# Spreading the factors of the norms with matmuls whose stationary operand is one column read for all columns

**Profile.** How to read it: one execution, slowest core, us unless ns; L and a number is a source line. 1 busy time by engine, 2 the same in 40 slices (tenths; PEclk the granted TensorE clock), 3 DMA queues, 4 the chain that set the end, 5 groups by cost and what they waited for, 6 DMA issues and landing times.

```text
span 2939.6 us, 40486 instructions
## 1 busy us (share of the span) xinstructions
PE 2798.4 (95%) x15678; PEld 2386.4 (81%) x15678; DVE 1831.7 (62%) x2817; ACT 1311.1 (45%) x2194; POOL 519.1 (18%) x523
## 2 busy tenths in 40 slices
PE   6997998999999999999899999999999898899999
PEld 5776776888888898977678999889897676688988
DVE  6466664564557665746857566675664875575855
ACT  4444553322224443443734344444443775543533
POOL 1000223000001221201303112022110543131211
PEclk9998998999999999999899999999999998899999
DMA  4212103332323554632024465345561110134643
GB/s 152 72 58 65 64 23 97 93 101 94 99 76 98 137 140 140 172 109 74 15 72 131 120 165 130 121 129 140 151 155 45 49 44 22 43 79 136 186 121 115
DMA packets 110382, 296.51 MB, mean 101 GB/s; under 512 B 12368, under 2 KB 14288, under 8 KB 109936
## 3 DMA queue, kind: packets, MB, share of 16 engines
q1 hardware_dynamic: 87696, 248.68, 26.0%
q0 software_dynamic: 21344, 43.15, 8.9%
q10 hardware_dynamic: 1152, 2.10, 0.2%
HBM read 291.78 MB, written 2.10 MB: 100 GB/s over the span
## 4 chain that ended last, share of the span: by engine, by line
PE 83%; DVE 8%; ACT 4%; issue 3%; POOL 2%; DMA 0%; DVEq 0%; ACTq 0%; POOLq 0%
PE ps L324 81%; DVE WL L335 3%; DVE SC L347 2%; PE ps L327 2%; ACT WH L332 1%; ACT SC L332 1%; DVE SC L335 1%; POOL SC L335 1%; DVE SM L353 0%; ACT HH L332 0%; POOL SC L342 0%; DMA PR<-par 0%; ACT L332 0%; DVE X L335 0%; DVE PTL L335 0%
## 5 line engine op out<-in xcount | busy, mean ns | idle before, releaser
L335 DVE TENSOR_TENSOR WL<-WF,WH 128x1024 fp32r<-128x1024 f32 (+3 forms) x609 | 718.1, 1191 | 366.5 <-ACT WH L332 361.5
L332 ACT ACTIVATE WH<-WF 128x1024 fp32r<-128x1024 f32 (+3 forms) x609 | 577.9, 962 | 667.4 <-PE ps L324 637.2
L324 PE MATMUL ps<-HH,WH 128*128 128x512 f32 (+1 forms) x1104 | 441.7, 400 | 15.1 <-DVE HL L347 14.3
L324 PE MATMUL ps<-HL,WH 128*128 128x512 f32 (+1 forms) x1104 | 432.9, 392 | 0.0
L324 PE MATMUL ps<-HH,WL 128*128 128x512 f32 (+1 forms) x1104 | 432.7, 392 | 0.0
L324 PE MATMUL ps<-AH,WH 128*128 128x512 f32 x880 | 344.9, 392 | 19.7 <-DVE WL L335 15.8
L324 PE MATMUL ps<-AL,WH 128*128 128x512 f32 x880 | 342.7, 389 | 0.0
L324 PE MATMUL ps<-AH,WL 128*128 128x512 f32 x880 | 342.5, 389 | 0.0
L324 PE MATMUL ps<-B,WH 128*128 128x256 f32 x1632 | 300.1, 284 | 2.5 <-DVE WL L335 2.2
L335 POOL TENSOR_TENSOR SC<-SC 128x256 f32<-128x256 f32 (+2 forms) x100 | 118.7, 1193 | 1033.5 <-DVE SC L347 1026.9
L370 POOL DMA_DIRECT2D WF<-wall x136 | 130.8, 970 | 801.9 <-DMA WF<-wall 768.6
(11 more groups left out here) (314 smaller groups left out, 4919.0 us busy)
## 6 DMA issues: line engine op xcount, KB each, us to landing
WF<-wall SPq DMA_DIRECT2D x329, 512.0 KB, 3.5
WF<-wall SPq DMA_DIRECT2D x221, 256.0 KB, 3.0
WF<-wall POOLq DMA_DIRECT2D x136, 256.0 KB, 4.3
WF<-wall SPq DMA_DIRECT2D x40, 384.0 KB, 4.0
X<-xT ACTq DMA_DIRECT2D x8, 256.0 KB, 12.4
X<-xT POOLq DMA_DIRECT2D x8, 256.0 KB, 2.9
outT<-X POOLq DMA_DIRECT2D x8, 256.0 KB, 2.3
WF<-wall SPq DMA_DIRECT2D x4, 288.0 KB, 12.8
```

The lines of the kernel that those rows point to most:

```text
L324: return self.real.matmul(o, l, r, start=start, stop=stop, skip_group_check=True)
L332: return self.real.activation(o, i, func, bias=bias, scale=scale, accum_out=accum_out)
L335: return self.real.tensor_tensor(o, a, b, op) if self.real is not None else Uncounted()
```

**Timings so far.**

- time, median of 3 runs: 2935.5 us (2934.2 to 2938.65)
- the profiled execution: 2942.0 us, span 2939.6 us
- TensorE matmul (PE) busy: 2798.4 us, 95%
- TensorE weight load (PEld) busy: 2386.4 us, 81%
- VectorE (DVE) busy: 1831.7 us, 62%
- ScalarE (ACT) busy: 1311.1 us, 45%
- GpSimd (POOL) busy: 519.1 us, 18%
- mean granted TensorE clock: 0.976 of full speed
- chain that ended last, by engine: PE 83%, DVE 8%, ACT 4%, issue 3%, POOL 2%

**Reference program.**

```python
def rmsnorm(x, w):
    xf = x.astype(jnp.float32)
    y = xf * lax.rsqrt(jnp.mean(xf * xf, axis=-1, keepdims=True) + EPS)
    return (y * w.astype(jnp.float32)).astype(x.dtype)
...
    qn = apply_rope(rmsnorm(nq.reshape(B, S, N_HEADS, N_DH), q_norm_w), cos, sin)
    ks_t = to_groups(apply_rope(rmsnorm(kv_heads(ks), kslc_norm_w), cos, sin))
...
    h2 = rmsnorm(x, norm2_w)
```

**Modification.** The reciprocal stays in its small tile (RT, or a tile of SM), and the wide tile and the copy that wrote it are gone. `spread` reads the stationary operand from the small tile with a stride of zero: one column for all 128 columns. Where a pair of heads is normed, each head has a column of its own, so each block of 128 tokens takes two matmuls of 64 columns, whose results go to partitions 0 to 63 and 64 to 127, in place of one matmul of 128 columns. The small tile is given back after `spread` and no longer after `widen`.

```diff
@@ rms_spread (TensorE)
-                e.wait_ge(*x_wide[s])
+                e.wait_ge(*rt_ready[s])
...
                 for t in range(4):
                     tk = slice(128 * t, 128 * t + 128)
-                    done = e.matmul(bank("X", "xw", s)[:, tk], tile("X", "xwide", s)[:, tk], cc("ident"), True, True)
+                    done = e.matmul(bank("X", "xw", s)[:, tk], RT[:, t:t + 1].broadcast_to([128, 128]), cc("ident"), True, True)
@@ token_spread (TensorE)
-            def token_spread(ph, stage, key, p, wide, parts):
+            def token_spread(ph, stage, key, p, r, parts, heads):
                 for t in range(4):
-                    done = e.matmul(p[0:parts, 128 * t:128 * t + 128], wide[:, parts * t:parts * t + parts], cc("ident"),
-                                    True, True)
+                    for g in range(heads):
+                        n = parts // heads
+                        done = e.matmul(p[n * g:n * g + n, 128 * t:128 * t + 128],
+                                        r[:, 2 * t + g:2 * t + g + 1].broadcast_to([128, n]), cc("ident"), True, True)
                 done.then_inc(*spread(ph, stage, key))
...
-                    token_spread(ph, "spread", key, bank(ph, "w", key), tile(ph, "wide", key), rope_of(ph, key)[0])
+                    token_spread(ph, "spread", key, bank(ph, "w", key), small(ph, "r", key), *rope_of(ph, key)[0:2])
@@ rms_wide (VectorE)
                 e.reciprocal(RT[:, :], RT[:, :]).then_inc(*rt_ready(s))
-                for w in tile_left("X", "xwide", s):
-                    e.wait_ge(*w)
-                e.wait_ge(*rt_ready[s])
-                e.tensor_copy(tile("X", "xwide", s).rearrange("p (t d) -> p t d", t=4),
-                              RT[:, :].unsqueeze(2).broadcast_to([128, 4, 128])).then_inc(*x_wide(s))
@@ widen (VectorE)
-            def widen(ph, stage, key, r, wide, parts, heads):
+            def inverse(ph, stage, key, r, heads):
                 v = r[:, 0:8].rearrange("p (t h) -> p t h", t=4)[:, :, 0:heads]
-                e.reciprocal(v, v).then_inc(*stepped(ph, stage, key))
-                e.wait_ge(*stepped[ph, stage, key])
-                e.tensor_copy(wide[:, 0:4 * parts].rearrange("p (t h d) -> p t h d", t=4, h=heads),
-                              v.unsqueeze(3).broadcast_to([128, 4, heads, parts // heads])).then_inc(*widened(ph, stage, key))
+                e.reciprocal(v, v).then_inc(*widened(ph, stage, key))
@@ tables of the pools
-SM_DROPS = {"normed": "m", "widen": "r", "h_widen": "hr", "c_normed": "cm", "c_widen": "cr"}
+SM_DROPS = {"normed": "m", "spread": "r", "h_spread": "hr", "c_normed": "cm", "c_scaled": "cr"}
```

More of the change, by code:

```diff
@@ L675 @@
             "down": "down", "c_take": "lat", "c_root": "cn", "c_scaled": "cw"}
[L676 to L681, removed]
+SC_TAKES = {"raised": "P", "take": "y", "squares": "sq", "roped": "s", "h_squares": "hq",
+            "h_take": "hy", "x_bent": "xy", "c_largest": "cW", "s_gated": "sy", "q_take": "pad",
+            "q_conv": "qg", "tile": "xq", "c_take": "cy", "c_squares": "csq"}
+SC_DROPS = {"turned": "P", "added": "y", "sums": "sq", "done": "s", "h_sums": "hq",
+            "h_scaled": "hy", "x_turned": "xy", "c_turned": "cW", "s_parts": "sy", "v_turned": "y",
+            "q_conv": "pad", "q_parts": "qg", "x_sums": "xq"}
 SM_TAKES = {"largest": "m", "root": "r", "h_root": "hr", "c_largest": "cm", "c_root": "cr"}
-SM_DROPS = {"normed": "m", "widen": "r", "h_widen": "hr", "c_normed": "cm", "c_widen": "cr"}
+SM_DROPS = {"normed": "m", "spread": "r", "h_spread": "hr", "c_normed": "cm", "c_scaled": "cr"}
 SECOND_KEYS = ("mk1", "mk3", "mk5", "mk7")
@@ L800, in sc_drops @@
     if ph == "O" and stage == "c_scaled":
-        return [(ph, "cwide", key)] + [(ph, "cy", i) for i in ((2,), (0, 1))[key]]
+        return [(ph, "cy", i) for i in ((2,), (0, 1))[key]]
     return by(SC_DROPS, ph, stage, key)
@@ L992, in build @@
         rt_ready = signal("rt_ready")
-        x_wide = signal("x_wide")
         emptied = signal("emptied")
@@ L1043, in build @@
             "P": (turned, "turned"), "P0": (turned, "turned"), "P1": (normed, "joined"), "y": (pooled, "added"),
-            "sq": (summed, "sums"), "wide": (spread, "spread"), "hq": (summed, "h_sums"), "hy": (split_low, "h_scaled"),
-            "hwide": (spread, "h_spread"), "xy": (hidden, "x_turned"), "yk": (scored, "c_made"),
+            "sq": (summed, "sums"), "hq": (summed, "h_sums"), "hy": (split_low, "h_scaled"),
+            "xy": (hidden, "x_turned"), "yk": (scored, "c_made"),
             "cW": (turned, "c_turned"), "sy": (split_low, "s_parts"), "py": (split_low, "parts"),
@@ L1049, in build @@
             "t3": (split_low, "t"),
-            "cwide": (spread, "c_spread"), "cy": (split_low, "c_scaled"),
+            "cy": (split_low, "c_scaled"),
         }
         left_sm = {
-            "m": (normed, "normed"), "m0": (normed, "joined"), "m1": (pooled, "normed"), "r": (widened, "widen"),
-            "hr": (widened, "h_widen"), "cm": (normed, "c_normed"), "cr": (widened, "c_widen"), "vg": (stepped, "gated"),
+            "m": (normed, "normed"), "m0": (normed, "joined"), "m1": (pooled, "normed"), "r": (spread, "spread"),
+            "hr": (spread, "h_spread"), "cm": (normed, "c_normed"), "cr": (spread, "c_spread"), "vg": (stepped, "gated"),
         }
@@ L1104, in tile_left @@
                 return [x_summing[s, m + 1] if m < 7 else x_summed[s]]
-            if kind == "xwide":
-                return [x_widened[key]]
             if kind == "csq":
@@ L1726, in attend_stage @@
                         e.wait_ge(*w)
-                    token_spread(ph, "h_spread", key, bank(ph, "hw", key), tile(ph, "hwide", key), 128)
+                    token_spread(ph, "h_spread", key, bank(ph, "hw", key), small(ph, "hr", key), 128, 1)
             for stage, key in order["Q"]:
@@ L1920, in tensor_program @@
                 e.wait_ge(*widened["O", "c_widen", i])
-                token_spread("O", "c_spread", i, bank("O", "cw", i), tile("O", "cwide", i), 128)
+                token_spread("O", "c_spread", i, bank("O", "cw", i), small("O", "cr", i), 128, 1)
             n = piece["oukv"][0]
@@ L2789, in rope_stage @@
                 elif stage == "widen":
-                    parts, heads = rope_of(ph, key)[0:2]
                     e.wait_ge(*rooted[ph, "root", key])
-                    for w in tile_left(ph, "wide", key):
-                        e.wait_ge(*w)
-                    widen(ph, "widen", key, small(ph, "r", key), tile(ph, "wide", key), parts, heads)
+                    inverse(ph, "widen", key, small(ph, "r", key), rope_of(ph, key)[1])
                 elif stage == "scaled":
@@ L2870, in attend_stage @@
                     e.wait_ge(*rooted[ph, "h_root", key])
-                    for w in tile_left(ph, "hwide", key):
-                        e.wait_ge(*w)
-                    widen(ph, "h_widen", key, small(ph, "hr", key), tile(ph, "hwide", key), 128, 1)
+                    inverse(ph, "h_widen", key, small(ph, "hr", key), 1)
                 elif stage == "h_scaled":
@@ L3197, in vector_program @@
                 e.wait_ge(*rooted["O", "c_root", i])
-                for w in tile_left("O", "cwide", i):
-                    e.wait_ge(*w)
-                widen("O", "c_widen", i, small("O", "cr", i), tile("O", "cwide", i), 128, 1)
+                inverse("O", "c_widen", i, small("O", "cr", i), 1)
             for group, i, gain, lo, high in ((0, 2, pc("ckvn"), CKL[:, :], CKH[:, :]), (1, 0, pc("cqn", 0), CQL[:, 0, :], CQH[:, 0, :]),
```

**Effect.** Run time stayed within half a per cent, down by 0.18%.

The changed kernel takes 2932.8 us (median of 20 runs, 2927.6 to 2939.2); the kernel before took 2937.4 us in 20 runs beside it. The ratio is 0.9982, with a 95% interval of 0.9975 to 0.999: faster by 0.18%, about 5 us. I had forecast 2944 us, slower by 0.3%.

A forecast was written before the change was run, and what follows sets the result against it. The prediction took TensorE to bound the kernel. 14 us for extra matmuls, less 4 at waits for copies and 3 for VectorE's other late results, was given as +7 to +10 us, so about 2944 us, range 2927 to 2954 us.

The forecast's parts named there:

- That TensorE bounds the kernel: Whole kernel: TensorE is busy for 95% of the span, and the chain that ended last lies on it for 83%.
- The saving at the nine waits for a copy: TensorE's nine waits for a VectorE copy, 8.0 us in total: each shrinks by at most 0.43 us, about 4 us back.
- The 3 us that I added for VectorE's other late results: VectorE's other late results, above all low parts of weights (34.1 us of waits), may come earlier: an estimated 3 us saved.
- The price of eight matmuls in place of four: The 20 two-head spreads: 0.85 to 1.0 us more each, 17 to 20 us in all, about 14 us after hidden time.
- the strongest way to the other side: Two 64-column matmuls of a block may overlap, a pair costing one of 128: about 2929 us; chance of faster 0.22.
- The quarter that I took off: Perhaps a quarter of the 17 to 20 us for two-head spreads falls where TensorE would have waited anyway, leaving about 14.
- 14 - 4 - 3: Whole kernel, in us: 14 for extra matmuls, less 4 at waits for copies, less 3 for VectorE's other late results.
- the +10 of the range: Whole kernel: upper end of the predicted net change, given as +7 to +10 us slower.

**Why the prediction was wrong: the cost of the split was a guess of 17 to 20 us and is 2.3 us.**

**That TensorE bounds the kernel** was right: the chain that ended last lies on it for 83% before and after, and giving VectorE back its 54 copies, where nobody waits for them, cost nothing (2927.2 us with them, 2926.8 us without, all else equal).

**The saving at the nine waits for a copy, about 4 us,** was right for the waits. TensorE idled 8.0 us just ahead of spreads before and 4.0 us after; a single one went from 1.03 to 0.57 us, by the copy that is gone. Between two kernels that differ only in the copies and in the tile that the spreads read (both with the spreads split and every large tile in its old buffer) the copy's removal was worth 6.6 us at equal clock, standard error 1.0, so some 2 us lie elsewhere and are not located. The 3 us that I added for VectorE's other late results are not that: with the copies put back where nobody waits for them the kernel was as fast.

**The price of eight matmuls in place of four, 17 to 20 us, cut to 14 for hidden time,** is the step that failed. I priced each extra matmul at the 0.25 us of a full one, since it still moves 128 columns. Measured from the first matmul to the next stage's first, a lone two-head spread went from 0.81 to 1.02 us and two in a row from 1.70 to 1.90 us, elsewhere it was less, in all 2.3 us for twenty spreads. The reason is the one that I had named as the strongest way to the other side: the two matmuls of a block write different halves of the columns, and run at the same time. The records start 6 to 7 ns apart in pairs. The decisive run kept all eight matmuls and only changed their order, first the four of one half, then the four of the other: the spread grew to 1.51 us and the kernel's whole gain was gone (ratio 1.0004, 0.999 to 1.0017, where the change had 0.9982). Even there the halves overlap where one follows the other: in one half weight loads start 0.11 us apart, as they do with 128 columns, and in the middle of the spread 0.05 us apart. So a matmul of 64 columns is no cheaper; it has company.

The quarter that I took off for time in which TensorE would have waited anyway had no ground either: all nine waits stood ahead of spreads with one head, none ahead of the twenty that grew. And my sum, 14 - 4 - 3, gives +7; the +10 of the range has no term behind it.

By the Trainium skill, page TensorEngine Tiling (Array Packing), section Key Properties, different tiles of the array can load weights and multiply in parallel; the trace agrees, with 16 records in 1.03 us when the halves take turns and in 1.51 us when they overlap only in the middle. The same section says that changing the tiling mode drains the engine. The trace agrees there too: the last record of a two-head spread and the first of the stage behind it start 0.20 us apart, where the pairs within it are 0.11 us apart; the 0.2 us of a spread is paid once for two spreads in a row, and where parts of 64 and 32 columns took turns, two spreads of 96 columns went from 1.7 to at least 5.6 us. I gave this outcome 0.22 and 2929 us; the even split of the columns, which stood in the diff, should have made it the likeliest case. That 2929 lies near the measured 2932.8 us is partly luck, since it leaves out the three effects below, which nearly cancel.

**What the prediction did not have at all** are three side effects, two of them at least as large as the saving at the waits:

- *Places in the pool: about 6.6 us lost at equal clock (standard error 0.9).* Tiles take the next free buffer in turn. With 54 takers gone, others got buffers that are freed late: ScalarE waited 1.5 us for GpSimd and TensorE 3.06 us for ScalarE at 1426 us (0.42 before), and there were new waits of 1.9, 0.6 and 0.7 us later. With the change made and each tile in its old buffer the kernel took 2926.8 us, 0.9964 of the kernel before.
- *Position of TensorE's code: 2 to 3 us gained.* Before, a fetch of code fell into each of the two loads whose weights TensorE needed at 987 and at 1593 us, the load landed up to 1.6 us late (after 4.4 us in place of 2.8 at 1593 us), and TensorE waited 0.6 to 1.5 us. The extra matmuls moved the fetches. Adding tiny matmuls to the kernel before while TensorE idles, as many as the split adds by then, made the same waits vanish and the kernel 0.11 to 0.15% faster (with 28 of them 0.9989, 0.9977 to 1.0; with 60 of them 0.9985, 0.9974 to 0.9997).
- *Granted clock: about 4.6 us gained, an estimate.* The timed runs of the kernel before had a mean granted clock of 0.9765, and 0.9765 again in a second set; those of the changed kernel had 0.9789. Within each kernel, 0.001 less of clock goes with 1.9 us more over 189 runs; by that slope it is 4.6 us, nearly the whole measured difference, but no run changed the clock by itself. All six kernels with the split had 0.9784 to 0.9789, the two with moved code 0.9761 and 0.9772, and the one with only the one-head spreads changed 0.9779 (standard errors 0.0003 to 0.0007). So it goes with the split and not with the position of the code; whether the shorter waits alone raise it, 0.9779 does not settle. Splitting all 54 spreads raised it no further. Why it is higher with the split stays open.

**The main cause of the measured outcome**, then: the 17 to 20 us that were to outweigh everything are 2.3 us, because the halves overlap. The kernel before with its two-head spreads split and nothing else changed took 2932.9 us, where it took 2938.1 unsplit: the split brought no loss at all. Taking the copies away as well, with every tile in its old buffer, gave 2926.8 us; letting the tiles move gave back 6 us, to the 2932.8 us of the change. At equal clock these three steps are 0.8 us faster, 6.6 us faster and 6.6 us slower.

By single effects the sum closes less well. A gain of 4.0 us at the waits, 2 to 3 us from moved code fetches and 4.6 us of clock, against 6.6 us for worse places in the pool and 2.3 us for the split, is about 2 us faster, 5 us measured. Some 3 us of the gain are not accounted for; at equal clock the sum gives 2 to 3 us slower and the runs 0.8 us faster. About 2 us of that gap are those by which the removal of the copies was worth more than its waits. The traces cannot close it, since one trace is one run, and two traces of the unchanged kernel differ by 10.8 us.

**What to carry to other kernels.**

Before pricing extra small matmuls by their number, look at which columns each writes, and when the width changes. Two of 64 columns that take turns between the halves cost about as much as one of 128, plus 0.2 us once for a run of them; the same eight with each half's four in a row took 1.51 us in place of 1.02; and unequal widths in turn (64 and 32) took more than three times as long as whole ones (5.6 us and 1.7). When a change removes a tenant from a pool that hands out buffers in turn, compare who follows whom in it before and after; here that took back about as much as taking the copies away gave (6.6 us each at equal clock), and keeping the old places was worth another 0.2%. A difference of 0.2% also needs the granted clock of each run beside it, and one run of the unchanged kernel against itself.

**What the runs showed of the hardware that I had not expected.**

- A stationary operand read with a stride of zero costs no more than a plain one: a one-head spread of 128 columns takes 0.81 us at full clock from RT or SM, as it did from the wide tile.
- Records of two matmuls of 64 columns in different halves start 6 to 7 ns apart, the pairs 0.11 us apart, which is the pace of single records of 128 columns. When each half's matmuls stand in a row, the halves still overlap where one follows the other (loads 0.05 us apart), and within one half the pace is 0.11 us.
- A change of width costs time by itself: the last record of one width and the first of the next start 0.20 us apart, and with 64 and 32 columns in turn each matmul takes 0.35 us.
- One packet of 16 KB of code, 0.9 us long, within a load of two times 256 KB delays the landing from 2.8 to 4.4 us, with a tail at 16 to 33 GB/s.
- The mean granted clock differs between kernels that do nearly the same (0.9765 and 0.9788 for kernels that differ in how 20 spreads are cut, 80 more small matmuls), and repeats within 0.0003 in further sets of runs of the kernel before.
